# One transformer layer on one core: the output-weight stores move ahead in the DMA queue, the head normalisation ahead on GpSimd

## The edit

On SyncE, the store of the second w_out slice of a pair and the load of the next slice move from behind `load_v(n + 1, 1)` to ahead of `send_v(n + 1, 1)`. On GpSimd, the mask of tile 2 of pairs 4 to 6 moves from between the second and the third weight split (one is made per kind K, V, Q) to behind the third; the normalisation of the pair before moves from within `mask_rest` (behind the mask of tile 6, `t == NT - 3`) to ahead of it, between the mask of tile 2 and the first unmasking, for pairs 4 to 6 and for the last pair, where it comes behind the issue of the w_out loads.

```diff
--- before.py
+++ after.py
@@ -878,14 +878,14 @@
                 if not banded(n + 1):
                     load_begin(n + 1)
                 store_k(n + 1, 1)
+                if n < PAIRS:
+                    store_wo(2 * n + 1)
+                if n + 1 < PAIRS:
+                    load_wo(2 * n + 2)
                 send_v(n + 1, 1)
                 if n + 2 < ALL:
                     load_cache_k(n + 2)
                 load_v(n + 1, 1)
-                if n < PAIRS:
-                    store_wo(2 * n + 1)
-                if n + 1 < PAIRS:
-                    load_wo(2 * n + 2)
                 if not banded(n + 1):
                     load_forget(n + 1)
                 store_k(n + 1, 2)
@@ -981,8 +981,6 @@
                     mask_sample(n)
                 if t == OWN_BIAS + 2 and n + 1 < ALL:
                     mask_begin(n + 1)
-                if t == NT - 3:
-                    normalise(n - 1, 0, TILES)
 
         pool.memset(head_ms[:, :, :], 1.0).then_inc(ms_set, 1)
         pool.memset(half[:, :], -0.5).then_inc(half_set, 1)
@@ -998,14 +996,14 @@
                 pool.wait_ge(w_hi_done, b - 2)
                 pool.tensor_tensor(w_lo[:, kind, :, :], raw[:, :, :], w_hi[:, kind, :, :], ALU.subtract)\
                     .then_inc(w_split, 1)
-                if j == 1 and n - 1 >= PAIRS:
-                    mask(n - 1, OWN_BIAS)
             if banded(n):
                 set_rel(n)
             if n - 1 >= PAIRS:
+                mask(n - 1, OWN_BIAS)
+            if n >= 2:
+                normalise(n - 2, 0, TILES)
+            if n - 1 >= PAIRS:
                 mask_rest(n - 1)
-            elif n >= 2:
-                normalise(n - 2, 0, TILES)
             if n <= PAIRS:
                 split_wo(2 * n - 2)
                 split_wo(2 * n - 1)
@@ -1016,6 +1014,7 @@
         pool.wait_ge(wo_stored, 32 * NC)
         for part in range(2):
             pool.dma_start(k["w_out_home"][part][:, :, :], k["w_out"][part].rearrange("c p n -> p c n")).then_inc(k["w_out_ld"], 16)
+        normalise(ALL - 2, 0, TILES)
         mask_rest(ALL - 1)
         for t in range(TILES):
             normalise(ALL - 1, t, t + 1)
```

## What the kernel has to compute

```python
qa, ka, va, fa, qb, kb, vb = split(h @ w_in)           # h: adaLN-modulated RMSNorm of x, 1024 columns
# group A, 8 heads of 64: causal, with a cumulative log-forget bias
s = qa @ ka.T * 64 ** -0.5 + f_q - f_k
s = where(kpos <= qpos, s, -inf);  o_a = softmax(s) @ va
# group B, 8 heads of 64: own chunk of 64 and 8 chunks before, with a relative-position bias
o_b = softmax(where(band, qb @ kb.T * 64 ** -0.5 + rel_bias, -inf)) @ vb
y = concat([head_rmsnorm(o_a, g_a), head_rmsnorm(o_b, g_b)]) @ w_out
x = x + g1 * y
x = x + g2 * hier_moe(modulate(rmsnorm(x)))            # 32 experts, top group, two experts in it
```

## Baseline

| | before |
|---|---|
| median of 3 runs | 1185.44 us (1182.02 to 1187.89) |
| the profiled execution | 1182.02 us, span 1180.2 us |
| busy: PE, DVE, ACT, POOL | 91%, 40%, 29%, 34% |
| PE busy in 370 to 440, 440 to 500, 500 to 570 us (pairs 4, 5, 6, roughly) | 69.70, 59.70, 69.70 us |
| PE busy in 570 to 625 us (pair 7, roughly) | 42.19 us |
| GpSimd, one tile's mask: save the block (L968), add the mask (L970), put the block back (L974) | mean 400, 731, 396 ns |
| GpSimd, normalisation of a pair: L937, L938, L943 (two parts) | mean 215, 3242, 2 x 1905 ns by the groups; 0.22, 3.24, 2.26 us in one pair's timeline |
| waits of DVE L1218 (row maximum) for POOL L970 (mask), 130 to 700 us | 2.1 us in 3 waits, longest 1.1 |
| granted clock of TensorE, 370 to 570 us and 570 to 625 us | 1.00 and 0.95 |

### Its profile

The page is one execution under the profiler, slowest core; times in us unless marked ns, Lnnn a source line. Parts: engine busy times, 40 slices in busy tenths (PEclk is TensorE's granted clock), DMA queues, the critical chain, the costliest instruction groups (busy, mean ns, idle before and its releaser), DMA issues. The chain is left out here.

```text
span 1180.2 us, 19766 instructions
## 1 busy us (share of the span) xinstructions
PE 1072.2 (91%) x6916; PEld 743.5 (63%) x6916; DVE 475.5 (40%) x1263; ACT 344.3 (29%) x1105; POOL 405.2 (34%) x386
## 2 busy tenths in 40 slices
PE   5799999999999999999977999827999999899955
PEld 2468798888889888888766888623333333333322
DVE  0732344544444454535561577661121212112137
ACT  2851343443344434443551222101111111111112
POOL 1232435546362443434261444433222222221001
PEclk9899999999999999999998999957999999999978
DMA  9956454444444433241694122329999999999775
GB/s 380 407 200 188 109 143 105 114 127 99 127 118 117 103 89 97 56 108 32 181 263 184 74 72 73 117 65 393 352 413 376 412 418 383 421 369 414 263 299 176
DMA packets 156058, 248.92 MB, mean 211 GB/s; under 512 B 75609, under 2 KB 127401, under 8 KB 145201
## 3 DMA queue, kind: packets, MB, share of 16 engines
q1 hardware_dynamic: 137632, 142.51, 37.4%
q10 hardware_dynamic: 7344, 78.71, 16.4%
q0 software_dynamic: 10976, 26.32, 6.0%
HBM read 214.02 MB, written 42.91 MB: 218 GB/s over the span
## 5 line engine op out<-in xcount | busy, mean ns | idle before, releaser
L2047 PE MATMUL moe_gu_ps<-a_gu,moe_xT_sb 128*64 x416 | 187.3, 604 | 5.9 <-DMA b_gu<-in_w_gu 4.0
L2050 PE MATMUL moe_gu_ps<-b_gu,moe_xT_sb 128*64 128x512 f32 x416 | 187.4, 605 | 0.0
L1039 PE MATMUL att_piece_ps<-hT_hi,w_hi 128*128 128x384 f32 (+1 forms) x528 | 185.1, 351 | 2.2 <-DVE att_k_blocks_sb L1189 1.2
L1039 PE MATMUL att_piece_ps<-hT_hi,w_lo 128*128 128x384 f32 (+1 forms) x528 | 173.2, 328 | 0.0
L1039 PE MATMUL att_piece_ps<-hT_lo,w_hi 128*128 128x384 f32 (+1 forms) x528 | 172.7, 327 | 0.0
L1232 DVE COPY att_pT_sb<-att_pT_ps 128x512 f32<-128x512 f32 (+2 forms) x192 | 94.2, 518 | 133.6 <-PE att_pT_ps L1086 133.3
L2047 PEld LDWEIGHTS moe_gu_ps<-a_gu,moe_xT_sb 128*64 128x64 f32 x416 | 57.5, 139 | 128.0 <-issue 128.0
L1346 ACT ACTIVATE keep_rows_all_sb<-att_o_ps,att_rden_sb 128x64 f32<-128x64 f32 x144 | 37.2, 309 | 249.5 <-PE att_o_ps L1109 249.5
L1039 PEld LDWEIGHTS att_piece_ps<-hT_hi,w_hi 128*128 128x128 f32 x528 | 99.7, 189 | 14.1 <-issue 9.1
L1328 ACT ACTIVATE att_probs_sb<-att_probs_sb,att_nmax_sb 128x640 f32<-128x640 f32 (+5 forms) x144 | 100.9, 703 | 12.5 <-DVE att_nmax_sb L1218 11.4
L1039 PEld LDWEIGHTS att_piece_ps<-hT_lo,w_hi 128*128 128x128 f32 x528 | 99.6, 189 | 0.0
(11 more groups left out here) (307 smaller groups left out, 1923.1 us busy)
## 6 DMA issues: line engine op xcount, KB each, us to landing
b_gu<-in_w_gu ACTq DMA_DIRECT2D x25, 2048.0 KB, 16.8
b_dn<-in_w_dn ACTq DMA_DIRECT2D x25, 1024.0 KB, 10.3
keep_rows_all_sb<-in_w_ada SPq DMA_DIRECT2D x10, 2048.0 KB, 11.9
a_gu<-in_w_gu SPq DMA_DIRECT2D x10, 2048.0 KB, 13.2
att_w_raw_sb<-in_w_qkv SPq DMA_DIRECT2D x21, 512.0 KB, 3.5
a_dn<-in_w_dn SPq DMA_DIRECT2D x10, 1024.0 KB, 20.8
w_out_parts<-keep_rows_all_sb SPq DMA_DIRECT2D x16, 512.0 KB, 4.3
in_w_ada_sb<-in_w_ada SPq DMA_DIRECT2D x2, 2048.0 KB, 19.4
```

Of the source, the lines that this page charges most:

```text
L1039: ins = pe.matmul(bank[:, 0:hi - lo], w[:, kind, kc, :], x[:, kc, lo:hi], start=(m == 0), stop=(m == 3 * NC - 1))
L2047: pe.matmul(gu_ps[p % 2][LANE[0], :], xT[:, c, LANE[0]], a_gu[:, bass.ds(slot, 1), c, :].rearrange("p a n -> p (a n)"), start=(c == 0), st ...
L2050: ins = pe.matmul(gu_ps[p % 2][LANE[1], :], xT[:, c, LANE[1]], b_gu[p % 3][:, c, :], start=(c == 0), stop=(c == NC - 1))
```

## Measured

Slower: a run takes 1.3% more time than it did.

| | before | after | ratio |
|---|---|---|---|
| median | 1184.15 us (4 runs) | 1201.74 us (1200.18 to 1203.37, 4 runs) | 1.0129, interval 1.0094 to 1.0164 |
| both once more, on one chip | 1186.34 us (17 runs) | 1198.76 us (1194.88 to 1202.14, 6 runs) | 1.0100, interval 1.0063 to 1.0137 |
| span of the profiled execution | 1180.2 us | 1199.7 us | |

The first ratio is that of the means of all executions: 21 of the kernel after (1194.65 to 1208.76 us, median 1199.27) and the 4 before. The change makes the kernel 1.0 to 1.3% slower. The forecast was 1190 us with 1196 as the upper end; the time lies above it.

What follows compares the result with a forecast made beforehand. TensorE was taken to bound the kernel where the change acts, filled by the next pair's projections in pairs 1 to 6. Pair 4's 3.2 and pair 7's 2.7 - 1.1 summed to +4.8 us: 1190 us, range 1184 to 1196.

Steps and rivals of the forecast that it cites:

- the step on the DMA queue: SyncE's queue, pairs 1 to 3: w_out's transfers ahead of V sends delay weight loads about 3 us, covered by spare time.
- Pair 4, forecast +3.2: Pair 4: late mask of tile 2 costs TensorE about 2.7 us, the normalisation ahead of tile 3's mask 0.5.
- The normalisation ahead of tile 3's mask: Pair 4: puts the mask of tile 3 at about 400.0 us; TensorE hides most of it, 0.5 us added.
- Pairs 5 and 6: Splits come 15 us ahead of their tile instead of 8, masks within 0.6 us of need: no loss.
- Pair 7, forecast +2.7 - 1.1 = +1.6: Pair 7: tile 3's bias at 588.2 instead of 585.50 us, +2.7; VectorE's 1.14 us idle ahead of tile 7 goes, -1.1.
- Pair 3, forecast 0: Pair 3: no loss, as spare time before the projections covers weight loads shifted by about 3 us.
- The rival in the forecast: Pairs 1 to 3: delayed weight loads reach TensorE, 3 us each, 1199 us; no own chance, slower by over 0.5% 0.35.

## Afterwards

### Why the prediction was wrong

The forecast was +4.8 us (1190 us, 1184 to 1196); measured were 1201.7 (median of four executions; 1199.3 of all 21) and, once more, 1198.8 us against 1184.2 and 1186.3, +12 to +18. The direction was right, and the losses in pairs 4 and 7 were named; both were sized too small, and the step on the DMA queue failed outright. With GpSimd's part of the change alone (1192.8 us) the time would have stayed in the range; what took it out is that step.

In what follows the loss of a pair is what its stretch of a trace, from a fixed instruction in one pair to the same one in the next, is longer than before the change (63.3 us for pairs 3 and 4); that instruction is the mark of its pair. Pair 7 goes on to the end of attention. The whole change was traced twice.

**The main cause: GpSimd reaches two masks late.** With GpSimd's part alone the kernel took 1192.8 us against 1185.5 (ratio 1.0061, 1.0041 to 1.0082): 0.61%, of 1.0 to 1.3% for the whole change. Its trace loses 4.5 us in pair 4 and 3.9 in pair 7, nothing elsewhere. What SyncE's part adds is smaller and differs between executions: 1187.9 us alone (ratio 1.0027, 1.0000 to 1.0054), with 1.0 to 8.6 us lost in pair 3 in three traces, and 4.7 us by the medians when only the load of w_out is put back in the whole change (1194.1 against 1198.8 us).

**Pair 4, forecast +3.2, measured +3.6 to +4.7.** The mechanism was as forecast: the mask of tile 2 now stands behind the third weight split and VectorE waits 5.8 to 6.8 us for it (6.4 forecast), of which TensorE's projection hides the larger part; TensorE idles 2.1 to 3.1 us at once (2.7 forecast). The term that was missing is TensorE's clock. With the late mask alone, pair 4 lost 3.74 us while TensorE idled 2.21; the granted clock of the 5 us around the end of that gap was 0.72, where it was 1.00 over the whole stretch from 370 to 570 us before. In three more traces with the late mask the gaps were 2.42, 2.93 and 3.13 us and the losses 3.96, 4.46 and 4.65: each time the gap and 1.5 us more, at 0.66 to 0.70 behind the gap. The normalisation ahead of tile 3's mask was forecast at 0.5 us; VectorE waits 4.1 us for that mask, but only in one trace does TensorE, 0.84 us, and there the clock stayed at 1.00 and pair 4 lost 3.63. Pairs 5 and 6 lost nothing, as forecast (66.68 and 66.67 us against 66.67 and 66.66), though VectorE waits 0.8 us for the mask of tile 3 in each.

**Pair 7, forecast +2.7 - 1.1 = +1.6, measured +3.9 to +6.1.** Three things were off. The normalisation was taken to start when GpSimd is free; it waits 1.40 us more for ScalarE's squares of the last tile of pair 6, which the old place, four tiles on, had hidden. So VectorE idled 4.7 us for tile 3's mask and TensorE 5.2, where it had idled 0.9, and tile 3 came 4.3 us later, not 2.7. The clock then fell to 0.5 to 0.6 for 5 us behind that gap, in one trace for 10 us, so that tiles 3 to 7 took 1.2 to 3.4 us longer. And of the 1.14 us that VectorE idled for GpSimd ahead of tile 7 at most 0.45 came back: it waits 0.69 us for the scores there instead, which stood right behind. The trace of before is itself no steady ground here: 1.6 us of its 98.75 are a granted clock of 0.83 behind tile 7. Four traces in which pair 7 is unchanged have 97.2 to 99.6 us (mean 98.6), four with the new order 102.6 to 104.9 (mean 103.3), so +4.7 us is the better size.

**Pair 3, forecast 0, measured 1.0 to 8.6.** The step that failed: that the new order in the DMA queue shifts the transfers behind it by about 3 us and that spare time covers it. First, the shift is larger. With the move made in that one pair alone, the V send went out 38.6 us behind the mark of the pair ahead instead of 25.6: 13.0 us later, for the split, the store's landing and the load. That alone was still covered (63.34 us against 63.33, ratio 1.0015, 0.9997 to 1.0033). Second, it grows. SyncE and GpSimd feed each other in a ring: V send, weight loads, load of the relative bias, GpSimd's work on it, the normalisation, two splits of w_out with a store and a load between, and the V send again. Before the change the second store was the last thing in the ring and delayed nothing that TensorE needed; the ring turned in the 63.3 us of a pair, paced by TensorE. With the store, its landing and the load ahead of the V send in every pair, the V sends followed each other in 65.3 to 69.3 us: with SyncE's part alone they went out at 175.01, 241.80 and 308.98 us. So seen from TensorE's work the V send falls back by 1.5 to 6.2 us from one banded pair to the next, to 41.8, 42.8 and 47.4 us behind the mark in pair 3 of the three traces, and there it lands behind the transpose that reuses its buffer (VectorE waits 2.8, 3.2 and 8.1 us). With the whole change and only the load of w_out put back behind the V traffic, so that the V send no longer waits for the store to land, it went out at 33.7 us, the pair lost nothing (63.33 us) and the kernel took what GpSimd's part alone costs (ratio 1.0057, 1.0029 to 1.0084). The rival in the forecast, that the delayed weight loads reach TensorE in pairs 1 to 3, had the place (queue ahead of TensorE) with the wrong path: it was the reuse of the V buffer, not the weights, that ended last, and only one pair pays.

This term is 1 us in one execution and 8.6 us in another, although up to pair 4 the three traced kernels are the same program. The send lands around the moment at which it is needed, so small delays decide. In the execution that lost 8.6 us it stood 2.7 us later than in the other trace of the whole change in pair 1, 3.6 in pair 2 and 4.6 in pair 3, where the last store before it took 6.7 us until the next load could be issued, against 5.3. And a TensorE gap of 1.35 us left the granted clock at 1.00, while after the gap of 6.29 us it was 0.50 for some 4 us, which adds about 2 us to the loss. The Trainium skill's "TensorE: Matmul & The Clock Gate" (What's actually happening) has 1.2 GHz as the idle state and 2.4 GHz as the state after activity; the trace agrees, 0.50 after 6.29 us of idle and 1.00 again from 328 us on.

The load waits for its store because both use one buffer. The Trainium skill's "DMA: Bandwidth & Descriptors" (Why a DMA increments its semaphore by 16 and not by 1) says that each DMA engine taking part in a transfer raises the semaphore only after its own data has landed. The trace agrees: the load that waits is issued 5.3 to 6.7 us behind the second pair of stores, 2 x 512 KB written to HBM.

What stays open: the two parts were not shown to add exactly. 0.61% and 0.27% make 0.88%, inside the interval of the second measurement and just below that of the first. What made the V send later in pairs 1 and 2 of the slower execution was not found. And with the late mask alone the executions fell in two groups 4 us apart (1186.6 to 1187.0 and 1190.9 to 1191.6 us); the trace is of the lower one, and what the others lost is not known.

### What to carry to other kernels

When an issue moves in an in-order queue, ask whether what it waits for depends in turn on what is now behind it; if so, compare the period of that ring with the period of the bottleneck. Here the move cost nothing in the first pairs, as 13 us of delay fitted in, and then up to 8.6 us in the third, when a ring 2 to 6 us too long had used up the slack. A wait for a transfer to land, placed ahead of traffic that feeds the bottleneck, is the part of such a move to leave out: putting only the load back took away the loss of that pair. And work on a side engine goes behind the small result that another engine needs next, not ahead of it: 1.1 us of masking behind a 3.4 us split and 5.7 us of normalisation cost 7.3 us of the kernel by the medians (1192.8 against 1185.5 us).

### What the runs showed of the hardware that was not expected

A gap in TensorE's work costs more than itself. With 5.19 us idle in pair 7, the stretch behind it ran at a granted clock of 0.52; with 6.29 us in pair 3, at 0.50. Stretches of the first trace of the whole change:

```profile
603.00:608.40 5.40, 0.21 (x4) 0.05 (x2) 1.33 (x4) 1.12 (x3) 3.72 (x5) 0.78 1.12 383
608.40:613.00 4.60, 4.60 (x29) 3.57 (x29) 1.21 (x4) 1.67 (x9) 1.93 (x4) 0.52 1.13 389
613.00:618.00 5.00, 4.12 (x44) 3.32 (x43) 3.45 (x9) 2.89 (x11) 1.53 (x3) 1.00 1.16 368
```

TensorE is busy 4.60 of 4.60 us in the second row, at about half speed (1.2 GHz), and back at 1.00 (2.4 GHz) in the third. In the second trace the same gap was followed by 10 us at 0.53 and 0.50.

Shorter gaps are less certain. Behind gaps of 2.21, 2.42, 2.93 and 3.13 us in pair 4 the 5 us stretches had 0.72, 0.66, 0.66 and 0.70, and the pair lost the gap and 1.5 us more; behind one of 2.10 us the clock stayed at 1.00. Ahead of the values of tile 7 in pair 7 TensorE idled 1.86 us before the change and 1.89 us with SyncE's part alone: the same 28 products then took 2.88 us in the one trace and 1.75 us in the other, and attention ended 1.6 us later. So a single trace carries differences of 1 to 2 us that are not the edit's.
